# A 19-stage block on one core: first loads by halves and row tiles, later gate loads, and other orders in the mixers

**Profile.** How to read it: one execution, slowest core, us unless ns; L and a number is a source line. 1 busy time by engine, 2 the same in 40 slices (tenths; PEclk the granted TensorE clock), 3 DMA queues, 4 the chain that set the end, 5 groups by cost and what they waited for, 6 DMA issues and landing times.

```text
span 3331.9 us, 48269 instructions
## 1 busy us (share of the span) xinstructions
PE 3228.4 (97%) x18934; PEld 2725.3 (82%) x18934; DVE 1844.8 (55%) x2023; ACT 1561.7 (47%) x1896; POOL 187.4 (6%) x187
## 2 busy tenths in 40 slices
PE   7999999999999999989999999999999999999899
PEld 6878888887788889978888978888767888898787
DVE  4467556545545557555554655554655455475544
ACT  4446544444544446454454444444545444464543
POOL 0000001000000300300000000000410000003000
PEclk8999999999999999999999999999989999999999
DMA  7543554555255654225555555565513556551354
GB/s 228 189 149 121 183 189 159 182 186 168 95 189 164 193 186 153 78 91 192 187 184 189 169 164 186 173 195 189 158 52 114 185 173 197 177 159 60 115 188 139
DMA packets 415536, 537.14 MB, mean 161 GB/s; under 512 B 22956, under 2 KB 361084, under 8 KB 415152
## 3 DMA queue, kind: packets, MB, share of 16 engines
q1 hardware_dynamic: 413612, 528.76, 49.2%
q0 software_dynamic: 1792, 6.49, 0.8%
HBM read 534.13 MB, written 1.05 MB: 161 GB/s over the span
## 4 chain that ended last, share of the span: by engine, by line
PE 90%; DVE 4%; ACT 4%; DMA 1%; issue 1%; SPq 0%; ACTq 0%; DVEq 0%
PE banks L133 24%; PE banks L135 24%; PE banks L134 24%; PE banks L130 3%; PE banks L131 3%; PE banks L132 3%; PE banks L318 2%; PE banks L1891 1%; DVE w_lo L114 1%; ACT w_hi L106 1%; DMA raw<-ffn_w_up 1%; PE banks L253 1%; PE banks L1274 1%; PE banks L1003 1%; PE banks L1286 1%
## 5 line engine op out<-in xcount | busy, mean ns | idle before, releaser
L114 DVE TENSOR_TENSOR w_lo<-raw,w_hi 128x2048 fp32r<-128x2048 f32 x508 | 1169.6, 2307 | 663.6 <-ACT w_hi L106 663.5
L106 ACT ACTIVATE w_hi<-raw 128x2048 fp32r<-128x2048 f32 x508 | 970.6, 1916 | 509.5 <-PE banks L135 423.4
L133 PE MATMUL banks<-w_hi,xT_hi 128*128 128x512 f32 (+2 forms) x2588 | 1011.8, 391 | 38.8 <-DVE w_lo L114 14.6
L135 PE MATMUL banks<-w_hi,xT_lo 128*128 128x512 f32 (+2 forms) x2588 | 998.1, 386 | 0.0
L134 PE MATMUL banks<-w_lo,xT_hi 128*128 128x512 f32 (+2 forms) x2588 | 996.4, 385 | 0.0
L133 PEld LDWEIGHTS banks<-w_hi,xT_hi 128*128 128x128 f32 (+1 forms) x2588 | 491.1, 190 | 139.6 <-DVE w_lo L114 19.6
L135 PEld LDWEIGHTS banks<-w_hi,xT_lo 128*128 128x128 f32 (+1 forms) x2588 | 490.3, 189 | 98.0
L134 PEld LDWEIGHTS banks<-w_lo,xT_hi 128*128 128x128 f32 (+1 forms) x2588 | 491.4, 190 | 92.2
L133 PE MATMUL banks<-w_hi,hidT_hi 128*128 128x512 f32 x1056 | 411.9, 390 | 0.0
L135 PE MATMUL banks<-w_hi,hidT_lo 128*128 128x512 f32 x1056 | 411.1, 389 | 0.0
L134 PE MATMUL banks<-w_lo,hidT_hi 128*128 128x512 f32 x1056 | 410.9, 389 | 0.0
(11 more groups left out here) (431 smaller groups left out, 2423.5 us busy)
## 6 DMA issues: line engine op xcount, KB each, us to landing
raw<-ffn_w_gate_up SPq DMA_DIRECT2D x352, 512.0 KB
raw<-ffn_w_down SPq DMA_DIRECT2D x264, 512.0 KB
raw<-ffn_w_gate SPq DMA_DIRECT2D x88, 512.0 KB
raw<-ffn_w_up SPq DMA_DIRECT2D x88, 512.0 KB
raw<-gdn_w_in SPq DMA_DIRECT2D x64, 512.0 KB
raw<-sc_w_in SPq DMA_DIRECT2D x24, 512.0 KB
raw<-nsa_w_in SPq DMA_DIRECT2D x20, 512.0 KB
raw<-rg_w_in SPq DMA_DIRECT2D x20, 504.0 KB
```

Source lines behind the costliest of these rows:

```text
L106: c.nc.scalar.activation(c.w_hi[r][:], c.raw[r][:], ACT.Copy).then_inc(c.sem("w_hi_split"), 1)
L114: c.nc.vector.tensor_tensor(c.w_lo[r][:], c.raw[r][:], c.w_hi[r][:].bitcast(F32), ALU.subtract).then_inc(c.sem("w_lo_split"), 1)
L133: mm(out, x_hi, w_hi, start=start, stop=False)
L135: return mm(out, x_lo, w_hi, start=False, stop=stop)
```

**Old kernel.**

| | before |
|---|---|
| time, median of 3 | 3331.31 us |
| the profiled execution | 3333.94 us, span 3331.9 us |
| TensorE matmul (PE) busy | 3228.4 us, 97% |
| VectorE (DVE) busy | 1844.8 us, 55% |
| ScalarE (ACT) busy | 1561.7 us, 47% |
| granted clock, mean | 0.985 |
| first matmul of transposes of x | 6.06 us |
| first product of the first slab | 14.88 us |
| the two gate loads of the recurrent block (GpSimd queue) | 1302.3 KB each, 13.4 and 19.2 us to landing |

**Reference program.**

```python
def swiglu(x, w_gate, w_up, w_down):
    return (jax.nn.silu(x @ w_gate) * (x @ w_up)) @ w_down
def rg_lru(x, w_a, b_a, w_x, b_x, lam):          # the gates: block-diagonal w_a and w_x
    r = sigmoid(einsum('bsnc,ncd->bsnd', xb, w_a) + b_a)
    i = sigmoid(einsum('bsnc,ncd->bsnd', xb, w_x) + b_x)
    log_a = -LRU_C * r * softplus(-lam)
    a, u = jnp.exp(log_a), jnp.sqrt(-jnp.expm1(2.0 * log_a)) * (i * x)
    # h[t] = a[t] * h[t-1] + u[t]
def short_conv_mixer(h, w_in, conv_w, w_out):
    b_gate, c_gate, xin = jnp.split(h @ w_in, 3, axis=-1)
    return (b_gate * causal_depthwise_conv_2(c_gate * xin, conv_w)) @ w_out
def first_block(x, ...):
    for layer in range(2):                        # layer 0: recurrent, layer 1: forgetting attention
        h = h + 0.5 * rms_norm(swiglu(rms_norm(h, ...), ...), ...)
        h = h + rms_norm(mixer(rms_norm(h, ...)), ...)
        h = h + 0.5 * rms_norm(swiglu(rms_norm(h, ...), ...), ...)
def second_block(x, ...):
    for layer in range(4):                        # gated delta, short conv, sparse attention, gated delta
        h = h + 0.5 * swiglu_2(rmsnorm(h, ...), ...)
        h = h + mixer(rmsnorm(h, ...))
        h = h + 0.5 * swiglu_2(rmsnorm(h, ...), ...)
```

**Patch.** At the head x comes in two column halves, the first slab in two halves of two row tiles each, alternating; both halves of x are awaited apart. The first two slabs are split in four parts (one row tile of 512 columns each), for the first slab between the copies of the tokens, and the products of the first stage wait part by part. Two groups of six small matmuls are added around the transposes of x's first half, and the square-root table is loaded ahead of the gains. The recurrent block's gate loads move from the start of the program to after 12 slabs have been used, as does the first load of the post-norm gain. In the short convolution the gated operand is split step by step, into a second half of the operand's buffers. The last projections of the attention and gated-delta stages wait for the operand pair by pair. The gated-delta Silu moves behind the first solver level, and one of its outputs ahead of a gating. The recurrent block's scan, splits, gelu and operand run in another order, in pairs of tiles.

```diff
+def dve_split_whole(c, dve, s):                  # high part by a copy on the vector engine
+    ...
+    c.nc.vector.tensor_copy(c.w_hi[r][:], c.raw[r][:]).then_inc(c.sem("w_hi_split"), 1)
+    dve_split(c, dve, s)
+SPLIT_PARTS = 4
+def act_split_part(c, act, n, q):
+    at = split_part(q)
+    c.nc.scalar.activation(c.w_hi[n][:, at], c.raw[n][:, at], ACT.Copy
+                           ).then_inc(split_part_done(c, n, q, "w_hi_split", "first_hi_parts")[0], 1)
+def dve_split_part(c, dve, n, q):
+    at = split_part(q)
+    dve.wait_ge(*split_part_done(c, n, q, "w_hi_split", "first_hi_parts"))
+    c.nc.vector.tensor_tensor(c.w_lo[n][:, at], c.raw[n][:, at], c.w_hi[n][:, at].bitcast(F32), ALU.subtract
+                              ).then_inc(split_part_done(c, n, q, "w_lo_split", "first_lo_parts")[0], 1)
 def wait_for_h(c, engine, st, m, t):
-        engine.wait_ge(c.sem("x_loaded"), 16)
+        for q in range(m + 1):
+            engine.wait_ge(c.sem(f"x_loaded{q}"), 16)
 def act_norm(c, act, st):                        # dve_norm alike
+    if n == 0:
+        act.wait_ge(c.sem("masks_made"), MASK_STEPS)
+        act_load_sqrt(c)
+        act.wait_ge(c.sem("gains_loaded"), 16)
     for k in range(KD):
         ...
+        if n == 0 and k in (1, 3):
+            act.wait_ge(c.sem("first_half_landed") if k == 1 else c.raw_landed[0], 32)
+            for q in (k - 1, k):
+                act_split_part(c, act, 0, q)
+    if n == 0:
+        act.wait_ge(c.raw_landed[1], 32)
+        for q in range(SPLIT_PARTS):
+            act_split_part(c, act, 1, q)
-    for n in range(RING) if n == 0 else st.late_slabs:
+    for n in range(2, RING) if n == 0 else st.late_slabs:
         act_split(c, act, slab_number(n, 0))
 def pe_norm(c, pe, st):
+        for _ in range(FIRST_BUSY_MATMULS):      # 6; again after each last-token transpose of x's halves
+            c.nc.tensor.matmul(c.bank[ACC + 3][:, 0:3 * P], c.ident_bf[:], c.causal_bf[:], start=True, stop=True)
+def sp_first_slab(c, sp, st, m):
+    k = slice(m * KD // 4, (m + 1) * KD // 4)
+    for dst, src in gate_up(0, 0, 0):
+        sp.dma_start(dst[:, k, :], src[:, k, :]).then_inc(c.raw_landed[0] if m else c.sem("first_half_landed"), 16)
 def pe_ffn: gate_up(s, half, chunk, first_norm)
+            if first_norm == 0:
+                pe.wait_ge(*split_part_done(c, n, k4, "w_lo_split", "first_lo_parts"))
 def pe_project(..., mixed=None)
+            if mixed is not None and s == 0 and tile == 0 and k < kd and k % 2 == 0:
+                pe.wait_ge(c.sem("mix_lo"), mixed + k // 2 + 1)
+            if mixed is not None and s == 0 and tile == 1 and k == 0:
+                pe.wait_ge(c.sem("mix_lo"), mixed + 4)
 def pe_sc
-    pe.wait_ge(c.sem("sc_gated_lo"), w_b.steps)
-    pe_project(c, pe, w_out)
+    pe_project(c, pe, w_out, ready=lambda q: pe.wait_ge(c.sem("sc_gated_lo"), 2 * q + 2), operand_home=KD)
 def pe_fa / pe_gdn / pe_nsa
-    pe.wait_ge(c.sem("mix_lo"), 4 * (st.operand + 1))
-    pe_project(c, pe, w_out)
+    pe_project(c, pe, w_out, mixed=4 * st.operand)
 def act_gdn
-    scalar.activation(v.gate[:], v.gate[:], ACT.Silu).then_inc(c.sem("gdn_silu_gate"), 1)
     ...
+        if m == 1:
+            scalar.activation(v.gate[:], v.gate[:], ACT.Silu).then_inc(c.sem("gdn_silu_gate"), 1)
 def dve_gdn
+    outputs(1, 1)
     gated(0, 0)
-    outputs(1, 1)
     gated(0, 1)
 def act_rg
     decays(0); decays(1)
-    act_split(c, act, next_split(w_gate, 0, 0))
     tangents(0); tangents(1)
-    act_split(c, act, next_split(w_gate, 1, 0))
     roots(0); roots(1)
+    act.wait_ge(c.sem("w_hi_split"), w_gate.slab + RING + 1)
+    act_split(c, act, next_split(w_gate, 1, 0))
+    gelu(0, 6, 3)
     ...
 def dve_rg
-        for n in range(LRU_HALVES[j].start, LRU_HALVES[j].stop):
+        for n in lru_pair(j):
             last = vector.tensor_tensor_scan(v.rec[:, n, :], v.y[:, n, :], v.i[:, n, :], 0.0, ALU.mult, ALU.add)
     ...
 def build
-            sp.dma_start(c.h[:], x...).then_inc(c.sem("x_loaded"), 16)
-            sp.dma_start(c.gains[:], small["gains"]).then_inc(c.sem("gains_loaded"), 16)
+            for m in range(2):
+                sp.dma_start(c.h[:, :, cols_of(m)], x...[:, :, cols_of(m)]).then_inc(c.sem(f"x_loaded{m}"), 16)
+                if m == 0:
+                    sp.dma_start(c.gains[:], small["gains"]).then_inc(c.sem("gains_loaded"), 16)
+                sp_first_slab(c, sp, stages[0], m)
 ...
+            pool.wait_ge(c.sem("slab_used"), FIRST_LOADS)      # 4 * RING = 12
             for st in stages:
                 POOL_STAGES[st.kind](c, pool, st)
+                if st is stages[0]:
+                    pool_rg_gates(c, pool)
```

More of the change, by code:

```diff
@@ L115, in dve_split, with split_part, split_part_done @@
                               ALU.subtract).then_inc(c.sem("w_lo_split"), 1)
+def dve_split_whole(c, dve, s):
+    n, r, before = s
+    dve.wait_ge(c.raw_landed[r], 32 * before + 32)
+    dve.wait_ge(c.sem("slab_used"), n - RING + 1)
+    dve.wait_ge(c.sem("w_hi_split"), n)
+    c.nc.vector.tensor_copy(c.w_hi[r][:], c.raw[r][:]).then_inc(c.sem("w_hi_split"), 1)
+    dve_split(c, dve, s)
+SPLIT_PARTS = 4
+def split_part(q):
+    return slice(q * SLAB // SPLIT_PARTS, (q + 1) * SLAB // SPLIT_PARTS)
+def split_part_done(c, n, q, whole, part):
+    if q == SPLIT_PARTS - 1:
+        return c.sem(whole), n + 1
+    return c.sem(part), (SPLIT_PARTS - 1) * n + q + 1
+def act_split_part(c, act, n, q):
[7 more added lines that the diff above has]
+                              ).then_inc(split_part_done(c, n, q, "w_lo_split", "first_lo_parts")[0], 1)
 def sp_load(c, sp, s, pairs):
@@ L186, in act_norm @@
         act_sum_squares(c, act, st)
+    if n == 0:
+        act.wait_ge(c.sem("masks_made"), MASK_STEPS)
+        act_load_sqrt(c)
+        act.wait_ge(c.sem("gains_loaded"), 16)
     for k in range(KD):
         act.wait_ge(c.sem("xn_transposed"), 4 * n + k // 2 + 1)
-        if k == 0 and n == 0:
-            act.wait_ge(c.sem("gains_loaded"), 16)
         c.nc.scalar.activation(c.xT_hi[:, k, :], c.bank[NORM_BANKS[k // 2]][:, (k % 2) * SEQ:(k % 2 + 1) * SEQ],
@@ L221, in dve_norm @@
                 last.then_inc(c.sem("xn_ready"), 1)
+    if n == 0:
+        dve.wait_ge(c.sem("gains_loaded"), 16)
     for k in range(KD):
         dve.wait_ge(c.sem("xT_hi_ready"), KD * n + 2 * (k // 2) + 2)
-        if k == 0 and n == 0:
-            dve.wait_ge(c.sem("gains_loaded"), 16)
         c.nc.vector.scalar_tensor_tensor(
@@ L229, in dve_norm @@
         ).then_inc(c.sem("xT_lo_ready"), 1)
-    for n in range(RING) if n == 0 else st.late_slabs:
+        if n == 0 and k in (1, 3):
+            for q in (k - 1, k):
+                dve_split_part(c, dve, 0, q)
+    if n == 0:
+        for q in range(SPLIT_PARTS):
+            dve_split_part(c, dve, 1, q)
+    for n in range(2, RING) if n == 0 else st.late_slabs:
         dve_split(c, dve, slab_number(n, 0))
@@ L236 @@
 BUSY_MATMULS = 14
+FIRST_BUSY_MATMULS = 6
 def pe_norm(c, pe, st):
@@ L257, in pe_norm @@
                 last.then_inc(c.sem("xn_transposed"), 1)
+        if n == 0 and t == TOKS - 1:
+            for _ in range(FIRST_BUSY_MATMULS):
+                c.nc.tensor.matmul(c.bank[ACC + 3][:, 0:3 * P], c.ident_bf[:], c.causal_bf[:], start=True, stop=True)
 def ffn_views(c, st):
@@ L274, in ffn_views @@
     return gate_up, down
+def sp_first_slab(c, sp, st, m):
+    gate_up, _ = ffn_views(c, st)
+    k = slice(m * KD // 4, (m + 1) * KD // 4)
+    for dst, src in gate_up(0, 0, 0):
+        sp.dma_start(dst[:, k, :], src[:, k, :]).then_inc(c.raw_landed[0] if m else c.sem("first_half_landed"), 16)
 def sp_ffn(c, sp, st):
@@ L279, in sp_ffn @@
     b = st.slab
-    sp_load(c, sp, slab_number(b, 0), gate_up(b % RING, 0, 0))
+    if b:
+        sp_load(c, sp, slab_number(b, 0), gate_up(b % RING, 0, 0))
     sp_load(c, sp, slab_number(b + 1, 0), gate_up((b + 1) % RING, 1, 0))
@@ L302, in gate_up @@
         n, r, _ = s
-        pe.wait_ge(c.sem("w_lo_split"), n + 1)
+        if first_norm != 0:
+            pe.wait_ge(c.sem("w_lo_split"), n + 1)
         for k4 in range(KD // 2):
             k = half * (KD // 2) + k4
+            if first_norm == 0:
+                pe.wait_ge(*split_part_done(c, n, k4, "w_lo_split", "first_lo_parts"))
             if first_norm is not None:
@@ L599, in sp_project, with pe_project @@
     step_loop(c.nc.sync, pr, one)
-def pe_project(c, pe, pr, after=None, ready=None, norm=None, operand=None):
+def pe_project(c, pe, pr, after=None, ready=None, norm=None, operand=None, operand_home=0, mixed=None):
     if norm is not None and pr.loop:
@@ L648, in one @@
                 out = c.bank[bank][0:m, tile * (hi - lo):(tile + 1) * (hi - lo)]
-            x_hi, x_lo = operand(k) if operand else (c.xT_hi[0:pr.rows, k, x], c.xT_lo[0:pr.rows, k, x])
+            x_hi, x_lo = operand(k) if operand else (c.xT_hi[0:pr.rows, operand_home + k, x],
```

(81 more changed lines are left out.)

**After the run.** The kernel now needs 1.5% less time.

The kernel takes 3282.45 us (median of 4 runs, 3281.71 to 3282.76) where the kernel before, beside it, takes 3330.32 us: 47.9 us less, a ratio of 0.985 with a 95% interval of 0.9837 to 0.9863. The prediction was 3299 us, between 3286 and 3313.

The account below looks back on a forecast made before the run. The tensor engine was taken as the bound, busy almost throughout except for waits where the change acts. Savings of 15 + 6 + 6 + 3 + 4 = 34 us, less 2 us for deferred gate loads, gave 3299 us, between 3286 and 3313.

Parts of the forecast that it names:

- The head: At the kernel's start: without early gate loads the second slab lands at about 13 us, its products end at 23; 15 us saved.
- The late gate loads' price of 2 us in the running loop: In the running loop: the deferred gate loads now meet the loop's slabs, so 2 us are taken off the gain.
- The failed step: Tensor engine, where the change acts: a removed wait comes off the end nearly one for one, unless another takes its place.
- four groups of waits: In the mixers: operand's low part 6 us, transposed operand 6, gated-delta wait behind the Silu 3, recurrent block's operand 4.
- The short convolution: In the short convolution: the 6.8 us wait for the operand's low part should nearly vanish, saving 6 us.
- The gated-delta Silu: In the gated-delta stages: the 5.8 us wait behind the Silu moves behind a later level that partly hides it; 3 us.
- The pairwise waits for the transposed operand: In the mixers: four waits for the transposed operand, 8.8 us, shrink to their first pair, saving 6 us.
- The recurrent block's order: In the recurrent block: the new order should save 4 us of the 5.0 us wait for its operand.

**Why the prediction was right in direction and short by a third.**

**The main cause of the outcome.** The 47.9 us are waits of the tensor engine that were taken away, many of them with a stretch at half clock behind them. Between the two traces the tensor engine is idle for 39.2 us less, and the matmuls that both kernels have take about 16.7 us less at a higher clock; 18 added matmuls take back about 4.5 us (2.10, 1.28 and 1.14 us in three groups of six). The largest single part is the two gate loads of the recurrent block: moved late alone they made the kernel 11.2 us faster, and put back alone they made the changed kernel 13.1 us slower (11.6 us with each set against the runs of before beside it).

**The head, priced at 15 us: right.** The first stage is 16.3 us shorter. The prediction had said that 2.67 MB of gate loads keep the second slab from landing before 26.74 us, and that without them it lands near 13 us; its copies now start at 13.36 us. That the 13 us came out is in part luck. The prediction let x and two slabs, 3.15 MB, come at 274 GB/s behind 6 us; by 13.36 us some 3.9 MB had come, with part of the third slab, but at 357 GB/s (between 6 and 15 us). It also counted the third slab among what had landed by 26.74 us, while the scalar engine's copy of it waited until 29.78 us. The Trainium skill's page "DMA: Bandwidth & Descriptors", section "Queues, rings and completion order", says that each DMA engine goes round-robin between the queues that have work. The traces agree: the gate loads came through another queue than the slabs, and in the first 30 us of the kernel before the two queues took 47.0% and 50.5% of the DMA engines' time. The second slab's loads, issued by 3.41 us, landed at 26.74 us, behind the gate loads issued at 4.70 and 5.43 us, which landed after 13.4 and 19.2 us.

**The late gate loads' price of 2 us in the running loop: not found.** After the change they are issued at 78.8 and 79.4 us, in the first stage, and from the head to the end of that stage the tensor engine waits 0.6 us for the hidden values and never for a slab.

**The failed step: a wait was priced by its idle time, or a part of it.** Behind a long wait the clock stands at half for some us, and the prediction counted that only in the head. In the mixers it priced parts of four groups of waits, 19 us in all; in the traces these stages became 34.9 us shorter, 24.8 us of it idle time and 10.1 us busy time at a higher clock. So the clock, put at nothing, is the larger part of what was missing, and idle time priced too low the rest: a wait of 2.7 us in the recurrent block, which fell to 0.4 us, was not in the sum at all. That the low clock is a cost of its own is shown by filling three waits of the kernel before with small matmuls: no wait became shorter, the clock stayed at 1.00, and the kernel was 5.6 us faster (ratio 0.9982, 0.9973 to 0.9992). The Trainium skill's page "TensorE: Matmul & The Clock Gate", section "HAM oscillation — how this bites in real kernels", says that a tensor engine left waiting falls back to its slow clock and starts the next stretch slow. The traces agree: after 6.8 us of waiting in the short convolution of the kernel before the granted clock was 0.50, that is 1.2 GHz, for the next 4 us, and 9 products passed where 19 pass at full clock.

Term by term:

- The short convolution was priced at 6 us and its stage became 8.9 us shorter: 6.8 us idle and 2.1 us clock.
- The gated-delta Silu was priced at 3 us, as partly hidden in its new place. Put back alone, in both stages, it cost 11.0 us in the median (single runs 3.5 to 13.6). In its new place it is hidden whole, for table load and Silu take 3.2 us while the next copy still waits 0.85 us for the tensor engine. With it put back, the two waits of 2.9 us were followed by a solver at clock 0.50 and 0.67; in the trace of the kernel before only the second was followed by a low clock.
- The pairwise waits for the transposed operand were priced at 6 us. Undone alone they cost 10.4 us, with 6.4 us of idle time (1.9, 1.4, 1.4, and 1.7 in sparse attention, where a slab split of 2.28 us on the vector engine takes the rest back).
- The recurrent block's order was priced at 4 us. Its stage became 9.6 us shorter in the traces, 5.0 idle and 4.6 clock; put back alone it cost 6.4 us in the timed runs, or 4.8 set against the runs of before. About 1 us of the clock does not belong to the order: the stage began at 0.58 in the kernel before and at 1.00 after, behind the same 2.8 us wait for the norm. How much of the rest does is open.

The parts undone singly (13.1, 6.4, 11.0 and 10.4 us), with 8.9 us of the short convolution and about 5 of the rest of the head, come to 55 us, or to 50 where each is set against the runs of before beside it. What is left over 47.9 us was not traced to a cause; it is within the spread of the kernel before, which runs from 3329 to 3337 us with a mean clock between 0.989 and 0.984.

**What to carry to other kernels.**

Price a wait of the busiest engine as its idle time plus what the next stretch loses at the lower clock: look at the granted clock behind the wait before summing. Here groups of waits were worth 1.3 to 1.9 times their idle time: 8.9 us for 6.8 in the short convolution, 11.0 for 5.8 behind the Silu, 10.4 for 6.4 at the last projections. For a wait of 2.8 or 2.9 us single executions differ, some with the low clock behind it and some without. Look also at which early loads nobody needs soon: two loads that were first used over 230 us later held up the second slab by 13 us.

**What was unexpected of the hardware.**

The clock also fell where no wait longer than 0.7 us stood ahead of it. In sparse attention of the kernel after, busy time by stretch:

```profile
2389.44:2393.44 4.00, 3.96 (x44) 3.97 (x46) 0.11 (x1) 1.60 (x3) 1.69 (x2) 0.61 0.00 0
2393.44:2397.44 4.00, 4.00 (x29) 3.19 (x30) 1.36 (x5) 0.00 (x0) 0.00 (x0) 0.50 0.00 0
...
2417.44:2421.44 4.00, 3.26 (x20) 2.78 (x19) 1.06 (x4) 3.51 (x11) 0.00 (x0) 0.98 0.00 0
```

and the same place in the kernel before, also 92 us behind the stage's start:

```profile
2434.93:2438.93 4.00, 3.96 (x67) 3.89 (x67) 0.15 (x2) 1.60 (x3) 1.68 (x2) 1.00 0.00 0
2438.93:2442.93 4.00, 4.00 (x14) 1.72 (x14) 2.12 (x6) 0.33 (x1) 0.00 (x0) 0.52 0.00 0
```

From 2393.44 to 2417.44 us PE is busy for at least 3.3 us of every 4, mostly with matmuls that use 64 of the array's rows or columns, some of which write only 15 columns, and the clock is 0.50 for over 20 us. The kernel before has the same stretch, but it begins about 3 us later there and ends earlier. That is why this stage gave only 0.2 us, although its wait became 1.7 us shorter: PE is idle for 1.7 us less and busy for 1.5 us more. What sets the beginning was not tried.
